# Recurrent mixer: transposed outputs, decay ends by transposes, reshaped joining and gate products

**Profile.** One profiled execution on the slowest core, in us unless ns is written; L12 is line 12 of the kernel. 1 busy time (PEld: TensorE's weight loads), 2 busy tenths in 40 slices (PEclk: granted clock), 3 DMA queues, 4 the chain that ended last, 5 costly groups with the idle time before them and its releaser, 6 DMA issues. The chain is left out here.

```text
span 3553.7 us, 43316 instructions
## 1 busy us (share of the span) xinstructions
PE 3144.5 (88%) x15504; PEld 1927.3 (54%) x15504; DVE 1976.5 (56%) x4142; ACT 1243.4 (35%) x2994; POOL 543.9 (15%) x507
## 2 busy tenths in 40 slices
PE   8999999789999996896796999969968899699995
PEld 4555555368888886886454444434434445444442
DVE  3886685398989872896777000045437735400106
ACT  1112222245545542764672112212236623122213
POOL 0000100121111101121000110011036600010005
PEclk9999999788989986998897999989989999799997
DMA  7444134611111102242532999943234332499986
GB/s 269 162 164 146 54 92 144 204 33 39 39 35 37 33 25 74 78 168 88 177 134 103 350 391 376 365 170 131 95 113 127 115 125 95 174 390 365 361 294 219
DMA packets 358568, 582.22 MB, mean 164 GB/s; under 512 B 48806, under 2 KB 253654, under 8 KB 358250
## 3 DMA queue, kind: packets, MB, share of 16 engines
q1 hardware_dynamic: 285720, 345.84, 29.4%
q0 software_dynamic: 34560, 123.41, 9.6%
q10 hardware_dynamic: 38100, 110.51, 8.0%
HBM read 455.02 MB, written 124.68 MB: 163 GB/s over the span
## 5 line engine op out<-in xcount | busy, mean ns | idle before, releaser
L364 PE MATMUL inp__bank<-inp__hT,inp__w 128*128 128x512 f32 (+1 forms) x1536 | 559.5, 523 | 1.0 <-DVE inp__hT L508 1.0
L2703 PE MATMUL moe__bank<-kept__weights,moe__xT 128*128 128x512 f32 x1024 | 458.0, 600 | 21.7 <-DMA kept__weights<-in_moe_w_up_dram 17.5
L364 PEld LDWEIGHTS inp__bank<-inp__hT,inp__w 128*128 128x128 f32 x1536 | 289.2, 190 | 254.3 <-issue 239.8
L2703 PEld LDWEIGHTS moe__bank<-kept__weights,moe__xT 128*128 128x128 f32 x1024 | 191.1, 192 | 247.2 <-issue 245.3
L2150 PE MATMUL close__bank<-kept__weights,kept__catT 128*128 128x512 f32 x640 | 288.2, 605 | 16.4 <-ACT kept__catT L2253 7.5
L2821 DVE TENSOR_TENSOR moe__hid<-moe__sg,moe__bank 128x256 f32<-128x256 f32 x64 | 26.9, 421 | 485.9 <-ACT moe__sg L2764 485.9
L2720 PE MATMUL moe__bank<-moe__wdn,moe__hidT 128*128 128x512 f32 x512 | 230.4, 593 | 2.9 <-ACT moe__hidT L2768 2.9
L3117 PE MATMUL cq__bank<-kept__w_in,cq__hT 128*128 128x512 f32 x480 | 211.9, 599 | 2.9 <-DVE cq__hT L3253 2.9
L2150 PEld LDWEIGHTS close__bank<-kept__weights,kept__catT 128*128 128x128 f32 x640 | 121.9, 194 | 164.5 <-issue 154.1
L433 ACT ACTIVATE inp__z<-inp__bank 128x512 f32<-128x512 f32 (+1 forms) x96 | 50.4, 526 | 404.8 <-PE inp__bank L364 404.8
L525 DVE SCALAR_TENSOR_TENSOR inp__acc_m<-inp__wv,inp__c_silu,inp__acc_m 128x1024 f32<-128x1024 f32 x140 | 179.7, 1284 | 4.5
(11 more groups left out here) (469 smaller groups left out, 5888.8 us busy)
## 6 DMA issues: line engine op xcount, KB each, us to landing
kept__weights<-in_moe_w_gate_dram SPq DMA_DIRECT2D x64, 1024.0 KB, 8.8
kept__weights<-in_moe_w_up_dram SPq DMA_DIRECT2D x64, 1024.0 KB, 15.3
moe__wdn<-in_moe_w_down_dram ACTq DMA_DIRECT2D x64, 1024.0 KB, 8.4
inp__wv<-in_ada_w_dram SPq DMA_DIRECT2D x10, 4096.0 KB, 16.1
scratch_y_rows<-moe__y ACTq DMA_DIRECT2D x64, 512.0 KB, 8.7
scratch_zt<-inp__tb SPq DMA_DIRECT2D x32, 640.0 KB, 4.9
inp__w<-in_ab_w_in_dram POOLq DMA_DIRECT2D x31, 512.0 KB, 4.7
rwkv__rk<-scratch_zt SPq DMA_DIRECT2D x20, 512.0 KB, 3.9
```

What stands on the lines that cost most here:

```text
L364: mm = pe.matmul(zbank[j][g][:, 0:n], w[:, j, k, :], hT[:, k, t0:t0 + n], start=k == 0, stop=k == KC - 1)
L2703: mm = pe.matmul(bank[2 + j][:], xT[:, j, k, :], wgu[:, j, k].rearrange("p a n -> p (a n)"), start=k == 0, stop=k == KC - 1)
```

**Starting point.**

| what | us |
|---|---|
| median of 3 runs (3557.39 to 3564.1) | 3560.46 |
| span of the profiled execution | 3553.7 |
| TensorE busy in the span | 3144.5 |
| VectorE busy in the span | 1976.5 |
| ScalarE busy in the span | 1243.4 |
| first and last copy of a mixer output (start) | 781.3, 1366.3 |
| first and last sum of both directions in the closing stage (start) | 1684.7, 1840.1 |

**Reference program.**

```python
def step(state, inp):
    r_t, w_t, k_t, v_t, kk_t, a_t = inp
    sa = jnp.einsum('...vk,...k->...v', state, kk_t)
    state = (state * w_t[..., None, :] - sa[..., :, None] * (kk_t * a_t)[..., None, :]
             + v_t[..., :, None] * k_t[..., None, :])
    return state, jnp.einsum('...vk,...k->...v', state, r_t)
...
w_raw = (w0 + jnp.einsum('bsdr,drc->bsdc', w_low, w_up)).astype(f32)
decay = jnp.exp(-jnp.exp(-jax.nn.softplus(-w_raw) - 0.5))
iclr = jax.nn.sigmoid(a0 + jnp.einsum('bsdr,drc->bsdc', a_low, a_up))
...
y = bidir_merge(jnp.moveaxis(y, 0, 2))
mean = y.mean(-1, keepdims=True)
var = jnp.square(y - mean).mean(-1, keepdims=True)
y = ((y - mean) * lax.rsqrt(var + RW_GN_EPS)).reshape(B, S, W).astype(z.dtype) * gn_g + gn_b
...
return (y + bonus.reshape(B, S, W)) * gate
```

**Patch.**

- Level 5's second product works on blocks of 32 x 32 by tile position; before it multiplied whole 128-row operands that are zero elsewhere.
- Level 6's two products take all 128 rows (one operand is zero in the others); before they took 64. The gate product `low` x `up` takes 128 rows with zeros; before it took 65.
- The outputs are made transposed: the state, the values and the solved rows are the weights and the products move; before it was the other way round.
- The decays at the chunk's end are read from transposes of 32 rows of `dec`; before they came from a matmul with a column and an Exp.
- The outputs are stored transposed, and the closing stage turns their sum back: four transposes on TensorE and a copy on ScalarE for each tile, with the sum of directions in a function of its own. The closing gate product moves behind the first half of the projection.

```diff
-        low = ph.sb("low", [65, 2, 2, P])
-        up = ph.sb("up", [65, 2, 2, RW_W])
+        low = ph.sb("low", [P, 2, 2, P])
+        up = ph.sb("up", [P, 2, 2, RW_W])
...
-                    sp.dma_start(y_out[i % 2, row_of(i):row_of(i) + P, :], y[:]).then_inc(y_st, 16)
+                    sp.dma_start(y_out[i % 2, tile_of(i)], yT[:].rearrange("p q t -> p (q t)")).then_inc(y_st, 16)
...
+                def decay_ends(i):
+
+                    rows32 = quad(3 if i % 2 == 0 else 0)
+                    pe.wait_ge(dec_r, 3 * i + 2)
                     if have(i - 2):
                         pe.wait_ge(prod_ev, 8 * (i - 2) + 8)
                     for q in range(4):
-                        mm = pe.matmul(bank[3][:, q:q + 1], th[:, 0, q * P:(q + 1) * P], const("half"), start=True, stop=True)
-                    mm.then_inc(half, 1)
+                        mm = pe.transpose(bank[3][:, 32 * q:32 * q + 32], dec[rows32, 0, q * P:(q + 1) * P], ident[rows32, rows32])
+                    mm.then_inc(ends, 1)
...
-                    lo = (0, 3)[i % 2]
+                    hi, lo = (1, 0) if i % 2 == 0 else (2, 3)
                     if have(i + 1):
                         pe.wait_ge(prod_ev, 8 * (i + 1) + 8)
                     pe.wait_ge(y5_ev, 4 * i + 4)
                     for h in range(8):
-                        mm = pe.matmul(bank[2][:, 32 * h:32 * h + 32], XT[:, i % 2, h, :], Y5[:, i % 2, h, quad(lo)], start=True, stop=True)
+                        mm = pe.matmul(bank[2][quad(hi), 32 * h:32 * h + 32], XT[quad(hi), i % 2, h, quad(hi)], Y5[quad(hi), i % 2, h, quad(lo)],
+                                       start=True, stop=True, tile_position=(32 * hi, 32 * hi))
                     mm.then_inc(x64_mm, 1)
                     for e in range(2):
                         for q in range(4):
-                            mm = pe.matmul(bank[4 + e][:, q * P:(q + 1) * P], Y5[:, i % 2, 4 * e + q, :], XT[:, i % 2, 4 * e + q, :],
-                                           start=True, stop=True)
+                            for n in range(2):
+                                r, c = (2 * n + 1, 2 * n) if i % 2 == 0 else (2 * n, 2 * n + 1)
+                                mm = pe.matmul(bank[4 + e][quad(c), q * P + 32 * r:q * P + 32 * r + 32], Y5[quad(r), i % 2, 4 * e + q, quad(c)],
+                                               XT[quad(r), i % 2, 4 * e + q, quad(r)], start=True, stop=True, tile_position=(32 * r, 32 * c))
...
-                        mm = pe.matmul(bank[2][hi, 64 * h:64 * h + 64], BP[lo, i % 3, h // 4, h % 4, 0, hi], X[lo, i % 2, h, lo],
+                        mm = pe.matmul(bank[2][hi, 64 * h:64 * h + 64], BP[:, i % 3, h // 4, h % 4, 0, hi], X[:, i % 2, h, lo],
...
-                        mm = pe.matmul(bank[3][lo, 64 * h:64 * h + 64], Y6[hi, h, :], XT[hi, i % 2, h, hi], start=True, stop=True)
+                        mm = pe.matmul(bank[3][lo, 64 * h:64 * h + 64], Y6[:, i % 2, h, :], XT[:, i % 2, h, hi], start=True, stop=True)
...
+                def out_before(i):
+
+                    d = i % 2
+                    if i > 0:
+                        pe.wait_ge(y_ev, i)
+                    for q in range(4):
+                        pe.matmul(bank[0][:, q * P:(q + 1) * P], Hp[:, d, q, :], arT[:, i % 3, q, 1, :], start=q == 0, stop=False,
+                                  skip_group_check=True)
+                        for e in range(2):
+                            c = (2 * q + e) * 64
+                            mm = pe.matmul(bank[0][64 * e:64 * e + 64, q * P:(q + 1) * P], v[:, d, c:c + 64], KP[:, d, e, q, 1, :],
+                                           start=False, stop=False, skip_group_check=True)
+                    mm.then_inc(pre_mm, 1)
...
-                            mm = pe.matmul(bank[0][:, c:c + 64], BP[:, i % 3, e, q, 1, :], Un[:, c:c + 64], start=False, stop=True,
-                                           skip_group_check=True)
+                            mm = pe.matmul(bank[0][64 * e:64 * e + 64, q * P:(q + 1) * P], Un[:, c:c + 64], BP[:, i % 3, e, q, 1, :],
+                                           start=False, stop=True, skip_group_check=True)
...
+                def end_columns(i):
+
                     if i > 4:
                         act.wait_ge(h_done, i - 4)
-                    act.wait_ge(half, i + 1)
-                    act.activation(ec[:, i % 5], bank[3][:, 0:4], ACT.Exp, bias=bias[:, 6:7]).then_inc(ec_r, 1)
+                    act.wait_ge(ends, i + 1)
+                    last = 31 if i % 2 == 0 else 0
+                    act.activation(ec[:, i % 5], bank[3][:, 0:P].rearrange("p (q t) -> p q t", t=32)[:, :, last], ACT.Copy).then_inc(ec_r, 1)
...
+                def turn_heads(i):
+
+                    if layer:
+                        return
+                    pe.wait_ge(y_sum, i + 1)
+                    if i > 1:
+                        pe.wait_ge(cat_r, i - 1)
+                    elif i > 0:
+                        pe.wait_ge(y_back, i)
+                    for q in range(4):
+                        mm = pe.transpose(bank[7][:, q * P:(q + 1) * P], yo[:, i % 3, 0, 0, q * P:(q + 1) * P], ident)
+                    mm.then_inc(y_tr, 1)
...
                     pe.wait_ge(heads_l[i % 3], 64 * (i // 3) + 64)
-                    if i > 0:
-                        pe.wait_ge(cat_r, i)
+                    pe.wait_ge(y_back, min(i + 2, NT))
                     pe.matmul(bank[7][:], glow[:, i % 3], gup[:], start=True, stop=True).then_inc(gate_mm, 1)
...
                 for s in range(0, NT + 2):
-                    if layer == 0 and have(s + 1):
-                        gate_product(s + 1)
                     if have(s):
                         project(s, 0)
+                    if have(s + 2):
+                        turn_heads(s + 2)
+                    if have(s + 1):
+                        gate_product(s + 1)
...
+                def heads_back(i):
+                    if layer:
+                        return
+                    act.wait_ge(y_tr, i + 1)
+                    act.activation(yo[:, i % 3, 0, 0], bank[7][:], ACT.Copy).then_inc(y_back, 1)
...
+                def directions(i):
+
+                    if layer:
+                        return
+                    r = i % 3
+                    ys, os_ = yo[:, r, 0, 0], yo[:, r, 1, 0]
+                    dve.wait_ge(heads_l[r], 64 * (i // 3) + 64)
+                    dve.tensor_tensor(ys, ys, yo[:, r, 0, 1], ALU.add).then_inc(y_sum, 1)
+                    jlink(dve.tensor_tensor(os_, os_, yo[:, r, 1, 1], ALU.add))
...
+                    dve.wait_ge(y_back, i + 1)
                     if i > 1:
                         dve.wait_ge(yn_r, RW_H * (i - 1))
-                    ys, os_ = yo[:, r, 0, 0], yo[:, r, 1, 0]
-                    jlink(dve.tensor_tensor(ys, ys, yo[:, r, 0, 1], ALU.add))
-                    jlink(dve.tensor_tensor(os_, os_, yo[:, r, 1, 1], ALU.add))
...
                     if have(s + 2):
-                        means(s + 2)
+                        directions(s + 2)
                     if have(s - 1):
                         scaled(s - 1)
+                    if have(s + 2):
+                        means(s + 2)
                     if have(s + 1):
```

More of the change, by code:

```diff
@@ L784, in rwkv_mixer @@
         Y5 = ph.sb("Y5", [P, 2, 8, P])
-        Y6 = ph.sb("Y6", [P, 8, 64])
+        Y6 = ph.sb("Y6", [P, 2, 8, 64])
         H = ph.sb("H", [P, 2, 4, P])
@@ L789, in rwkv_mixer @@
         Un = ph.sb("Un", [P, RW_W])
-        y = ph.sb("y", [P, RW_W])
+        yT = ph.sb("yT", [P, 4, P])
         bank = ph.banks(8)
@@ L797, in rwkv_mixer @@
         solve = BlockSolve(ph, const("unit"), const("eye4"))
-        cst, rk_l, kk_r, sq_r, rm_r, n_sum, n_root, rr_r, raw, th_r, cum, half, dec_r, ec_r, ops, kdir_r, ik_r, b_sum, zeroed, zero_st, scaled = (
+        cst, rk_l, kk_r, sq_r, rm_r, n_sum, n_root, rr_r, raw, th_r, cum, ends, dec_r, ec_r, ops, kdir_r, ik_r, b_sum, zeroed, zero_st, scaled = (
             ph.sem(n) for n in ("cst", "rk_loaded", "keys_scaled", "keys_squared", "bonus_rows", "norm_sum", "norm_root", "rr_ready", "raw_mm", "tanh_ready",
-                                "cum_mm", "half_mm", "decays", "ec_ready", "operands", "kdir_ready", "ik_ready", "bonus_summed",
+                                "cum_mm", "ends_turned", "decays", "ec_ready", "operands", "kdir_ready", "ik_ready", "bonus_summed",
                                 "zeroed", "zero_stored", "rows_scaled"))
@@ L807, in rwkv_mixer, with tile_of, row_of @@
                                 "state_read", "state_done", "y_stored", "vec", "vec_solve", "cleared"))
+        padded = ph.sem("rows_padded")
         low_l, v_l, b_st = ([ph.sem(f"{n}{j}") for j in range(2)] for n in ("low_loaded", "v_loaded", "bonus_stored"))
-        NCLEAR = 7 + 2
-        def row_of(i):
+        NCLEAR = 8 + 2
+        def tile_of(i):
             t = i // 2
             lo, hi = SEQ_TILES[t >= TP]
```

(74 more changed lines are left out.)

**Outcome.** The kernel needs nearly the same time, 0.31% less.

The changed kernel takes 3550.23 us (median of 7 runs, 3543.14 to 3551.93) against 3557.93 us for the kernel before on the same chip. The ratio is 0.9969 with a 95% interval of 0.9957 to 0.998, so it is faster by 0.3%: about 11 us by the ratio, 7.7 us by the two medians. The profiled execution spans 3541.2 us, 12.5 us less than before; at 3543.14 us it was the shortest of the seven, so differences read from its trace come out some us larger than those of the medians.

What follows compares the result with a forecast made beforehand. The prediction took TensorE as the mixer's bound until VectorE takes over, and TensorE as the closing stage's bound. It summed -50 + 25 + 3 = -22 us to 3538 us, range 3500 to 3570 us.

Steps and rivals of the forecast that it cites:

- VectorE's 27.6 us of busy time is the floor: Mixer: a 30.8 us step can fall towards VectorE's 27.6 us of work; 2.5 us per step, 20 steps, -50 us.
- The smaller join: Mixer: level 5's join products fall from 4.7 to about 1.2 us per step, so TensorE loses about 3.5 us.
- The granted clock stays at 0.88: Mixer: the granted clock, 0.88 before the change, was assumed to stay there.
- The way to the other side: Mixer clock falls, only 15 us saved; closing stage loses 35 us; about 3580 us; chance of slower 0.16.
- The transposed outputs cost and save nothing in the mixer: Mixer: outputs made transposed keep their record count and width, so they were priced at zero.
- The closing stage pays 2.5 us per tile: Closing stage: transposes, ScalarE copy and moved gate product add 25 us over 10 tiles; clearing and longer start about 3 us.
- Sum -22 us: Whole kernel: -50 us in the mixer, +25 and +3 us added, giving 3538 us; chance of faster 0.68.

**Why the prediction came out as it did.**

**The main cause of the measured gain is the gate product `low` x `up` on 128 rows instead of 65, which the prediction did not mention.** In the mixer TensorE at times waits for VectorE, and in the kernel before its clock fell to the lower level after four of seven such waits (the mixer's first step apart). On 65 rows the clock stays there through the gate product (3.78 us instead of 1.98), the two products of level 5's join (3.46 and 3.76 us instead of 1.87 and 2.03) and part of the decay sums, and four of 19 steps last 35.7 to 37.3 us instead of 29.7. On 128 rows the clock was back by the end of the gate product (1.98 to 2.75 us in the changed kernel, where behind four of eight falls it was back even before). With this alone changed, the kernel took 3546.97 us where the kernel before took 3557.7 us (ratio 0.9968), no less of a gain than the whole change; with this alone put back to 65 rows in a kernel that has all of the change but the transposed outputs, 3531.1 us (ratio 0.9926) became 3550.11 us (ratio 0.9971).

- *VectorE's 27.6 us of busy time is the floor a step can fall to, so 2.5 us of 30.8 us are to be had in each of 20 steps, 50 us in all.* This step failed. The ordinary step was already paced by VectorE, at 29.7 us: two more multiplications on VectorE made it 31.15 us and the kernel 27 us longer. The 30.8 us was an average of ordinary steps and four long ones. What could be had from the first to the last block solve was the excess of the long ones, 25 us. Behind the last block solve the trace shows 8 us more (60.1 to 52.0 us), 32 us in all to the last output and not 50; this end took 45 to 71 us over all profiles, and what gave the 8 us is not shown.
- *The smaller join takes about 3.5 us of TensorE's work per step, and this is the gain.* The size was somewhat too large: at the full level the joins of a step went from 3.74 to 1.10 us on the clock, 2.6 us (the mean records that the sum used held one long step at the lower level). The worth was wrong. With the small join alone the kernel took 3560.42 us (ratio 1.0009): TensorE waited for VectorE in ten steps instead of seven, and seven long steps of 31.6 to 33.2 us took the place of four longer ones. With the old join put back in the changed kernel the time was 3540.66 us, no loss.
- *The granted clock stays at 0.88.* On the mean it did (0.90), and this mean says little: what changed is how long the clock stays low after a wait, and whether the step then passes VectorE's 29.7 us. The way to the other side that the prediction named, a clock that falls because the small tiles leave TensorE waiting, is what the small join did by itself; with the rest of the change the clock fell more often still, after nine waits, but no step became longer than 30.4 us.
- *The transposed outputs cost and save nothing in the mixer.* In the steps that VectorE paces so it was. At the full level the last products of the outputs and the state update together fell from 3.08 to 2.03 us, the products with the state before them rose from 5.58 to 5.90 us, and no ordinary step changed by it. Behind the last block solve, where VectorE no longer paces, the three profiles with transposed outputs took 45 to 55 us to the last output and the five without 56 to 71 us: a gain there is possible, but these are single executions at different clocks and do not settle it.
- *The closing stage pays 2.5 us per tile, 25 us, and 3 us for clearing and a longer start.* This was sized well: ten tiles took 188.5 us instead of 166.6 us, and the start 4.5 us more. Of these 26 us, 20 are what had been named: 7.0 us of transposes (0.70 us per tile, where the sum had 0.45), 7.0 us of waiting for ScalarE's copy, and 6.0 us of waiting for the turned rows that the gate product used to cover; the other 6 us are not explained. With the outputs and the closing stage as before, and the rest changed, the kernel took 3531.1 us, 19 us less.
- *Sum -22 us.* It was about -11 us by the ratio: the cost held, the gain in the mixer was 32 us instead of 50, and it was put down to the wrong part. That the time came out as near as it did is in part luck, as most of the gain came from a part that the sum did not have and the part that it counted on gave nothing by itself.

What stays open: the gate product alone removed 16 of the 25 us of long steps. The rest went away in every kernel that also had level 6 on 128 rows and the decay ends together with either the small join or the transposed outputs; which of these it needs was not run. Nor was the changed kernel itself run with 65 rows: with its transposed outputs, whose last products are shorter, the clock was back before the gate product behind four of eight falls, so there its share may be smaller.

**What to carry to other kernels.**

Cut a pipelined loop into its steps before averaging it: here the ordinary step repeats within 0.03 us, and its 29.7 us, not the 28.1 us of busy time of the engine that paces it, is the floor. When a few steps are longer, look for the product in which a fallen clock recovers; a product on few rows that sits behind a wait can be given the full 128 rows with zeros, which in an ordinary step cost nothing here (1.98 us on 65 and on 128 rows). And an output layout that suits the producer is paid by the consumer: where TensorE is busy all the time there, as in this closing stage, the transposes and the copies that it waits for show in the time.

**What the runs showed of the hardware.**

TensorE can be busy without a gap and stay at its lower level. From 836 to 855 us of the kernel before it was busy all the time at a granted clock of 0.50. It worked on products of 65 rows, of 64 columns of weights and of 32 x 32 blocks, and on full ones, at 1.5 to 1.9 times their ordinary time; with 128 rows in the gate product the full level was back when that product ended, or before. On 65 and on 128 rows the gate product takes the same 1.98 us at the full level. In the Trainium skill, the section "LDWEIGHTS (loading the stationary operand)" of the page "TensorE: Matmul & The Clock Gate" says that loading weights takes its time by the columns and not by the rows; by that rule the zero rows add nothing to the load of 128 columns of weights. The trace agrees: a weight load of the gate product takes 189 ns on the mean at the full level, on 65 rows as on 128.

The section "HAM oscillation — how this bites in real kernels" of the same page of the Trainium skill tells of a loop in which a wait of 3 to 5 us for DMA sends the clock to half and the next burst begins there. The trace agrees on the fall: in the changed kernel, after waits of 2.72 and 0.50 us for VectorE, the 16 records of one product took 3.67 us, where they take 2.00 us in the step before, which had no such wait. It differs in the length of the wait: in the kernel before, the clock fell after 0.84 us of waiting (0.34 and 0.50 us), and did not fall after three waits as long; here the measurement decides.

Taking work away from an engine that is not the pace-setter brought its clock down more often: with the small join alone its clock fell after seven of ten waits for VectorE, before after four of seven, the first step apart in both. Long steps (granted clock 0.69 to 0.83) then came every second or third step, before (0.79 to 0.80) every third to sixth.
